# One layer of a hybrid attention and convolution trunk on eight cores: low parts of weights off GpSimd, four buffers for rows of x, exponentials behind the next projection's bank

## The chip, the cores and the metric

The kernel runs on the 8 cores of one Trainium2 chip as one program that each core executes on its own slice of the tokens; the cores do not talk to each other. The metric is the device time in microseconds of one execution, which is the time of the slowest core. Lower is better.

## The reference, cut to what matters

One layer over 2048 tokens of width 1024, in fp32. Attention is causal and windowed, three groups of four heads, with dilations 1, 4 and 16; beside it runs a gated convolution of width 3, and both are merged by sigmoid gates and projected once more.

```python
h = x * (1.0 + scale) + shift                      # scale, shift, gate from c
proj = h @ w_in[layer] + b_in[layer]
q, k, v, z_attn, u_x, g_b, g_c, z_conv, g_mix_a, g_mix_b = jnp.split(proj, split_pts, axis=-1)
...
o_attn = jnp.einsum('gbsh,gbshd->bshd', mix_w, jnp.stack(outs))   # groups (128,1),(512,4),(2048,16)
y_attn = (o_attn * jax.nn.silu(z_attn)) @ w_proj_attn[layer]
u = g_c * u_x
...                                                # conv = causal depthwise conv of width 3 over u
y_conv = (g_b * conv * jax.nn.silu(z_conv)) @ w_proj_conv[layer]
merged = jax.nn.sigmoid(g_mix_a) * y_attn + jax.nn.sigmoid(g_mix_b) * y_conv
sub = gate * (merged @ w_out[layer] + b_out[layer])
x = _layer_norm(DEEPNORM_ALPHA * x + sub, ln_g[layer], ln_b[layer])
```

## The kernel before, in words

Each core owns 256 tokens and reads 512 tokens of history. Features lie on partitions, so a projection is a tile of weights (128 x 1024, that is 8 blocks of 128 x 128) times the core's h.

**Three products for one.** An fp32 product is done as three products of the fp32r type. ScalarE rounds a tile of weights `w_raw` to `w_hi` (`round_w`, L997), and a subtraction makes the rest, `w_lo = w_raw - w_hi`, in the place of `w_raw` (`split_lo`, L488). TensorE then adds up high x high (L638), high x low part of h (L640) and low x high (L643), eight matmuls each. The order is by split number s. Of the 84 low parts, `on_pool` gives 21 to GpSimd (POOL): those of the eight ux tiles, and every fourth of the others; VectorE (DVE) does 63. Each of the two engines counts its own in a semaphore of its own.

**The order of the work** is written out by `plan()`: a list SEQ_PE of 198 items for TensorE. First the k-steps and the "ends" (q, k and v of the dilation-4 and -16 heads), then the "fills": the projections q, k, ux, gc, gb (three per convolution tile j, written ux5, gc5, gb5 for j = 5), v1, zc, za, ga, gm, and last pc, pa and out. Between the fills stand the steps of attention: qt0 to qt7 (the queries of the dilation-16 heads multiplied into key weights), S (scores), T (transposes of the probabilities), V (probabilities times x or v), X (a far V turned back, in two halves a and b). S0 to S7 are far tiles (dilation 16, `scores_of_far`, L747), which work on rows of x itself, not on projected keys; S8, S10, ... S22 are pairs of tiles of dilation 1 and 4 (`scores_of_pair`, L761 and L769). T comes three fills behind its S, V five, X six.

**All the other engines walk the same list** and do at each item what belongs to it, in order: ScalarE (ACT) copies a bank out, then rounds the tiles of `splits_after(n)`; DVE does its bank work, then the low parts of `splits_after(n)`. Five buffers of `w_hi`, five of pairs of `w_raw`, and three accumulator banks (`BANK_OF`) tie them together: a projection starts when the bank of three projections before has been copied out. For ux that is ACT's copy at L1149, for gc a DVE product at L1207 (u) that is followed by the convolution (L1416, L1421, and two of L1207 into xr), for gb a DVE product at L1207 (xr), for X half a ACT's four at L1130, for X half b DVE's four at L1398.

**Softmax of a score tile.** DVE adds the bias and takes the maximum (`bias_max`, L1285 to L1296); ACT takes the exponential (`soften`, L1003) and DVE inverts its sum (`invert`, L1300), both at the item right after S and ahead of that item's own work; ACT normalizes (L1009) one item later. Exponential and sigmoid need different tables in ACT, loaded by ACT_TABLE_LOAD.

**The loads** are all issued by SyncE (SP), in the order of a sorted list of jobs: weights (L538, a pair of tiles, 1 MB), x3t (the transposed rows of x for the far scores, L581, 0.5 MB each, two per score tile) and x3 (the rows for V, L583). x3t has two buffers, in `flow`; x3t r waits until the score tile that used its buffer is done, `S(r//2 - 1)`.

```python
jobs.append((POS["S", r // 2 - 1, 0] if r >= 2 else -1, 1, "x3t", r))
...
pe.wait_ge(x3t_sem[r], 16 * (a + 1))
```

Of the kernel before, what the change touches and what calls it, by code (L numbers as in the profile page):

```python
# [25 lines left out]
D = 1024  # L26
# [27 lines left out]
GW3 = D  # L54
I3 = OWN // DIL3
# [148 lines left out]
def on_pool(s):  # L204
    kind, t = TILES[SPLITS[s]][:2]
    if kind == "ks":
        return False
    if kind == "in" and T_UX <= t < T_GB:
        return True
    return kind == "in" and s % 4 == 0  # L210


ON_POOL = [on_pool(s) for s in range(len(SPLITS))]
# [22 lines left out]


def lo_count(s, pool):
    return sum(ON_POOL[x] == pool for x in range(s + 1))

# [39 lines left out]
def build(nc, w_all, w_ada_t, xt_ext, x3_t, x3, x_own, cols_h, consts_h, b_out, ln_g, ln_b, out):  # L280
# [4 lines left out]
    with ExitStack() as top:  # L285
        def sem(name):
            return top.enter_context(nc.semaphore(name))
# [39 lines left out]
        x3t_in = flow[:, 0:2 * D].rearrange("p (r k j) -> p r k j", r=2, k=KT)  # L327
        x3_in = flow[:, 2 * D:4 * D].rearrange("p (r d) -> p r d", r=2)
        gate_w = [xr[:].rearrange("p s n -> p (s n)")[:, KT * OWN:KT * OWN + D], gate_w3[:], flow[:, 2 * D:3 * D], flow[:, 3 * D:4 * D]]
# [79 lines left out]
        x3t_sem = [sem(f"x3t_in{r}") for r in range(2)]  # L409
# [3 lines left out]
        lo_dve, lo_pool = sem("lo_dve"), sem("lo_pool")  # L413
# [64 lines left out]
        def wait_lo(eng, t):  # L478
            s = split_no(t)
            eng.wait_ge(lo_pool if ON_POOL[s] else lo_dve, lo_count(s, ON_POOL[s]))  # L480

        def wait_item(eng, *key):
            eng.wait_ge(item_done, POS[key] + 1)

        def split_lo(eng, tt_op, s, done):
            t = TILES[SPLITS[s]]
            eng.wait_ge(hi_done, s + 1)
            tt_op(raw_tile(t, w_lo), raw_tile(t, w_raw), hi_tile(t).bitcast(F32), ALU.subtract).then_inc(done, 1)  # L488

# [26 lines left out]
        with nc.Block() as block:  # L516
            @block.sync
            def _(sp):
# [4 lines left out]
                for r in range(DIL3):  # L523
                    jobs.append((POS["S", r // 2 - 1, 0] if r >= 2 else -1, 1, "x3t", r))
                    jobs.append((POS["V", r // 2 - 1, 0] if r >= 2 else POS["q", 0, 0], 2, "x3", r))
# [40 lines left out]
                for frees, _, what, n in sorted(jobs):  # L566
# [13 lines left out]
                    if what == "x3t":  # L580
                        sp.dma_start(x3t_in[:, n % 2], x3_t[n]).then_inc(x3t_sem[n % 2], 16)  # L581
# [52 lines left out]
            def _(pe):
# [101 lines left out]
                def scores_of_far(a):  # L736
                    if a >= 2:
                        pe.wait_ge(biased, a - 1)
                    to = score[:, a % 2]
                    if a == 0:  # L740
                        pe.wait_ge(qt_act, KT)
                        pe.wait_ge(qt_dve, KT)
                    for r in range(2):
                        pe.wait_ge(x3t_sem[r], 16 * (a + 1))
                    for k in range(KT):
                        for r in range(2):
                            mm = nc.tensor.matmul(to[r * HEAD:(r + 1) * HEAD, 0:J3], qx[:, k, 2 * a + r], x3t_in[:, r, k],  # L747
                                                  start=(k == 0), stop=(k == KT - 1), skip_group_check=True)
                    return mm
# [231 lines left out]
            def _(act):  # L981
# [211 lines left out]
            def _(dve):  # L1193
# [431 lines left out]
```

## Time and profile before

| | us |
|---|---|
| median of 3 runs | 377.21 (376.09 to 395.12) |
| the profiled execution | 377.58 |
| its span on the slowest core, core 6 | 375.8 |
| spans of all cores | 370.4 to 375.8 |
| PE busy on core 6 | 351.8 (94%) |
| DVE busy | 252.9 (67%) |
| ACT busy | 203.9 (54%) |
| POOL busy | 62.2 (17%) |
| chain that ended last | PE 75%, DMA 11%, DVE 7% |

The span runs from a core's first instruction to its last; the profiled execution's own time is 1.8 us longer. In a timeline, a row gives start, length, engine, line, operation, and in brackets how long the engine stood idle just before and whose end released it. PEclk is the granted TensorE clock, 1.00 being the full one.

### The profile page before, as it was taken

The page shows a single profiled execution, that of the slowest core. Times are in us where ns is not written, and L with a number is a line of the kernel's source. Part 1 is how long each engine was busy: PE and PEld are TensorE (multiplying, and loading weights), DVE is VectorE, ACT ScalarE, POOL GpSimd, SP SyncE. Part 2 cuts the span into 40 slices and gives each one's busy share as a digit, 9 for nine tenths or more (in the row PEclk, how much of TensorE's full clock was granted, in tenths as well). Part 3 has the DMA queues.
Part 4 walks back from the last instruction along what each step waited for, and adds up shares of the span by engine and source line. Part 5 has one row for each costly group of instructions (what it writes and reads, how often), then busy time and mean ns, then how long its engine had stood idle before and what let it go on. Part 6 is the DMA issues. An engine that isn't in the chain of part 4 may idle for free.

```text
span 375.8 us, 7333 instructions; the slowest of 8 cores (370.4 to 375.8 us)
## 1 busy us (share of the span) xinstructions
PE 351.8 (94%) x2865; PEld 317.0 (84%) x2865; DVE 252.9 (67%) x447; ACT 203.9 (54%) x353; POOL 62.2 (17%) x34
## 2 busy tenths in 40 slices
PE   7779989999799999999889999999999999999991
PEld 6669879988788778787677779899999999999881
DVE  3877776754953247583858746576999936967867
ACT  2274749868533445554465645958647536442811
POOL 0111114222422022031222200201220220000000
PEclk9989999999999999999989999999999999999997
DMA  6999999956977999895735646355667597754002
GB/s 170 325 328 321 327 302 343 319 201 175 270 228 231 294 318 263 281 289 174 278 118 200 250 143 251 112 173 204 242 205 243 157 303 226 300 205 133 0 0 112
DMA packets 24136, 84.68 MB, mean 225 GB/s; under 512 B 2292, under 2 KB 3236, under 8 KB 23976
## 3 DMA queue, kind: packets, MB, share of 16 engines
q1 hardware_dynamic: 23960, 84.17, 68.9%
q8 instruction: 23, 0.38, 0.4%
q14 instruction: 9, 0.07, 0.1%
q10 hardware_dynamic: 144, 0.07, 0.1%
HBM read 83.15 MB, written 1.08 MB: 224 GB/s over the span
## 4 chain that ended last, share of the span: by engine, by line
PE 75%; DMA 11%; DVE 7%; ACT 2%; issue 2%; SPq 2%; DVEq 0%; ACTq 0%
PE acc L638 16%; PE acc L643 15%; PE acc L640 15%; DMA w_raw<-in_w_all 7%; PE score L747 4%; DMA flow<-in_x_t 4%; PE outp L799 3%; PE score L974 3%; PE acc L690 3%; PE acc L925 2%; DVE xr L1207 2%; PE outp L690 2%; PE score L690 2%; DVE wide L1207 1%; PE acc L912 1%
## 5 line engine op out<-in xcount | busy, mean ns | idle before, releaser
L488 DVE TENSOR_TENSOR w_lo<-w_raw,w_hi 128x1024 fp32r<-128x1024 f32 x63 | 84.6, 1351 | 46.7 <-ACT w_hi L997 46.1
L997 ACT CAST w_hi<-w_raw 128x1024 fp32r<-128x1024 f32 x83 | 85.9, 1047 | 54.7 <-DMA w_raw<-in_w_all 27.3
L488 POOL TENSOR_TENSOR w_lo<-w_raw,w_hi 128x1024 fp32r<-128x1024 f32 x21 | 51.6, 2458 | 190.8 <-ACT w_hi L997 190.8
L638 PE MATMUL acc<-h_hi,w_hi 128*128 128x256 f32 (+2 forms) x432 | 64.7, 292 | 1.9 <-ACTq L1151 1.8
L638 PEld LDWEIGHTS acc<-h_hi,w_hi 128*128 128x128 f32 x432 | 55.7, 190 | 10.0 <-issue 6.6
L643 PE MATMUL acc<-h_hi,w_lo 128*128 128x256 f32 (+2 forms) x432 | 62.2, 287 | 0.0
L640 PE MATMUL acc<-h_lo,w_hi 128*128 128x256 f32 (+2 forms) x432 | 62.0, 287 | 0.0
L643 PEld LDWEIGHTS acc<-h_hi,w_lo 128*128 128x128 f32 x432 | 57.1, 193 | 0.0
L640 PEld LDWEIGHTS acc<-h_lo,w_hi 128*128 128x128 f32 x432 | 56.9, 193 | 0.0
L1003 ACT ACTIVATE prob<-prob,neg_m 128x128 f32<-128x128 f32 (+2 forms) x24 | 10.9, 456 | 39.8 <-DVE neg_m L1296 39.8
L747 PE MATMUL score<-flow,wide 128*64 128x128 f32 x256 | 15.7, 276 | 3.0 <-DMA flow<-in_x_t 3.0
L627 POOL CAST h_lo<-lr 128x384 fp32r<-128x384 f32 x8 | 10.2, 1273 | 50.6 <-DVE lr L1204 50.6
L747 PEld LDWEIGHTS score<-flow,wide 128*64 128x64 f32 x256 | 13.9, 137 | 4.3 <-issue 4.2
L1207 DVE SCALAR_TENSOR_TENSOR xr<-u,cols,xr 128x256 f32<-128x256 f32 x16 | 16.0, 1000 | 0.6
L799 PE MATMUL outp<-flow,prob_t 128*64 128x512 f32 x64 | 15.5, 605 | 0.0
L690 PE MATMUL acc<-cv_hi,w_hi 128*128 128x256 f32 x48 | 9.2, 303 | 6.2 <-ACT cv_hi L1045 6.2
L690 PEld LDWEIGHTS acc<-cv_hi,w_hi 128*128 128x128 f32 x48 | 7.8, 200 | 8.2 <-ACT cv_hi L1045 5.0
L1398 DVE TENSOR_SCALAR wide<-acc,mod 128x128 f32<-128x128 f32 x32 | 10.9, 402 | 3.7 <-PE acc L912 3.6
L1165 ACT ACTIVATE wide<-acc,cols 128x256 f32<-128x256 f32 x16 | 7.5, 471 | 10.6 <-PE acc L643 10.6
L1130 ACT ACTIVATE wide<-acc,mod 128x128 f32<-128x128 f32 x32 | 12.0, 454 | 0.1
L1204 DVE TENSOR_TENSOR lr<-xr,cv_hi 128x768 fp32r<-128x768 f32 (+1 forms) x16 | 11.0, 686 | 0.7 <-ACT cv_hi L1045 0.6
L1207 DVE SCALAR_TENSOR_TENSOR u<-acc,cols,ux 128x258 f32<-128x258 f32 x8 | 3.9, 486 | 10.3 <-PE acc L643 10.2
(211 smaller groups left out, 601.5 us busy)
## 6 DMA issues: line engine op xcount, KB each, us to landing
w_raw<-in_w_all SPq DMA_DIRECT2D x40, 1024.0 KB, 7.1
flow<-in_x_t SPq DMA_DIRECT2D x16, 512.0 KB, 6.3
flow<-in_x SPq DMA_DIRECT2D x16, 512.0 KB, 5.9
wide<-in_w_ada_t SPq DMA_DIRECT2D x12, 512.0 KB, 13.8
flow<-in_w_ada_t SPq DMA_DIRECT2D x8, 512.0 KB, 10.2
w_raw<-in_w_all SPq DMA_DIRECT2D x7, 512.0 KB, 15.1
xr<-in_xt_ext SPq DMA_DIRECT2D x8, 384.0 KB, 12.6
xr<-in_w_ada_t SPq DMA_DIRECT2D x2, 512.0 KB, 4.4
```

The costliest lines, as they stand in the source:

```text
L488: tt_op(raw_tile(t, w_lo), raw_tile(t, w_raw), hi_tile(t).bitcast(F32), ALU.subtract).then_inc(done, 1)
L638: nc.tensor.matmul(to, w[0](k), x[0](k), start=(first and k == 0), stop=False, skip_group_check=True)
L640: nc.tensor.matmul(to, w[0](k), x[1](k), start=False, stop=False, skip_group_check=True)
L643: mm = nc.tensor.matmul(to, w[1](k), x[0](k), start=False, stop=(last and k == n - 1), skip_group_check=True)
L690: return nc.tensor.matmul(to, toks if u.values else w, w if u.values else toks, start=(first_of_bank and k == 0 and step == 0), stop=(k == ...
L747: mm = nc.tensor.matmul(to[r * HEAD:(r + 1) * HEAD, 0:J3], qx[:, k, 2 * a + r], x3t_in[:, r, k], start=(k == 0), stop=(k == KT - 1), skip_ ...
L799: mm = nc.tensor.matmul(outp[r * R3:(r + 1) * R3, half], pt[:, r * R3:(r + 1) * R3], x3_in[:, r, half * 512:(half + 1) * 512], start=True, ...
L974: mm = nc.tensor.matmul(y_ps[piece][:, 0:cols_n], toks, (hi, hi, lo)[step][:, first:first + cols_n], start=(k == 0 and step == 0), stop=(k ...
L997: nc.scalar.copy(hi_tile(t), raw_tile(t, w_raw)).then_inc(hi_done, 1)
L1130: nc.scalar.activation(px_rows(it.a, k), acc[:, BANK_OF[n], k * P:(k + 1) * P], ACT.Identity, scale=mod[:, k:k + 1], bias=mod[:, KT + k:KT ...
L1204: return nc.vector.tensor_tensor(o, a, b, op)
L1207: return nc.vector.scalar_tensor_tensor(out=o, in0=a, scalar=s, in1=b, op0=op0, op1=op1)
```

## The change

Three parts.

1. GpSimd makes no low parts any more. `on_pool`, `lo_count` and `split_lo` go; DVE makes all 84, counted by one semaphore `lo_done`.
2. x3t gets four buffers: the two in `flow`, a piece of `xr` behind the convolution's part, and `gate_w3`. x3t r is freed by `S(r//2 - 2)`, so two score tiles' rows are on the way at once. Loads 0, 1 and 3 have no condition and stand in the queue ahead of the first weights of the list; load 2 waits for the end of the v products and for all of the h copies on GpSimd.
3. Where a pair's S is followed by a fill, ACT's exponentials and DVE's inverses of that pair come after the fill's own bank work (and before its splits), not ahead of it. This is so for S8, S10, S12, S14, S18, S20 and S22 (S16 is followed by o3, which is no fill).

```diff
+X3T_ROOM = 4
...
-def on_pool(s):
-    kind, t = TILES[SPLITS[s]][:2]
-    if kind == "ks":
-        return False
-    if kind == "in" and T_UX <= t < T_GB:
-        return True
-    return kind == "in" and s % 4 == 0
...
+        x3t_in = [a.rearrange("p (k j) -> p k j", k=KT) for a in
+                  (flow[:, 0:D], flow[:, D:2 * D], xr[:].rearrange("p s n -> p (s n)")[:, KT * OWN:KT * OWN + D], gate_w3[:])]
...
-            eng.wait_ge(lo_pool if ON_POOL[s] else lo_dve, lo_count(s, ON_POOL[s]))
+            eng.wait_ge(lo_done, s + 1)
...
-                    jobs.append((POS["S", r // 2 - 1, 0] if r >= 2 else -1, 1, "x3t", r))
+                    jobs.append((POS["S", r // 2 - 2, 0] if r >= X3T_ROOM else POS["v2", 2, 0] if r == 2 else -1, 1, "x3t", r))
...
-                        sp.dma_start(x3t_in[:, n % 2], x3_t[n]).then_inc(x3t_sem[n % 2], 16)
+                        if n == 2:
+                            sp.wait_ge(nat_lo, KT)
+                        sp.dma_start(x3t_in[n % X3T_ROOM], x3_t[n]).then_inc(x3t_sem[n % X3T_ROOM], 16)
...
-                for n in range(len(SEQ_PE)):
-                    for s in splits_after(n):
-                        if ON_POOL[s]:
-                            split_lo(pool, nc.gpsimd.tensor_tensor, s, lo_pool)
...
-                    if before and before.kind == "S":
+                    late_exp = before and before.kind == "S" and before.a in PAIRS and it.kind in FILLS
+                    if before and before.kind == "S" and not late_exp:
                         for a in tiles_of(before):
                             soften(a)
...
+                    if late_exp:
+                        for a in tiles_of(before):
+                            soften(a)
                     for s in splits_after(n):
                         round_w(s)
...
-                    if not ON_POOL[s]:
-                        split_lo(dve, nc.vector.tensor_tensor, s, lo_dve)
+                    t = TILES[SPLITS[s]]
+                    dve.wait_ge(hi_done, s + 1)
+                    tt_op(raw_tile(t, w_lo), raw_tile(t, w_raw), hi_tile(t).bitcast(F32), ALU.subtract).then_inc(lo_done, 1)
...
+                    if late_exp:
+                        for a in scored:
+                            invert(a)
                     for s in splits_after(n):
                         split_w(s)
```

SP's queue, from the last pair of weights issued ahead of the sorted list on (w_raw is a pair of weight tiles; flow from in_x_t is x3t, flow from in_x is x3), before:

```order
L538 DMA w_raw<-in_w_all 128x2x1024
L581 DMA flow<-in_x_t 128x1024 x2
L538 DMA w_raw<-in_w_all 128x2x1024 x2
L583 DMA flow<-in_x 128x1024 x2
L538 DMA w_raw<-in_w_all 128x2x1024 x3
L581 DMA flow<-in_x_t 128x1024 x2
```

The same stretch of SP's queue now:

```order
L520 DMA w_raw<-in_w_all 128x2x1024
L565 DMA flow<-in_x_t 128x1024 x2
L565 DMA gate_w<-in_x_t 128x1024
L520 DMA w_raw<-in_w_all 128x2x1024 x2
L565 DMA xr<-in_x_t 128x1024
L567 DMA flow<-in_x 128x1024 x2
L520 DMA w_raw<-in_w_all 128x2x1024 x3
L565 DMA flow<-in_x_t 128x1024 x2
```

The two loads for S1 stood behind five pairs of weights; now one of them (into gate_w3) stands ahead of all five and one (into xr) ahead of the last three. The loads for S2 stand where those for S1 stood.

DVE around the start of qt (v from outp and turn are the copies of the v products; wide from score and outp are the copies of qt0, qt1, ...), before:

```order
L488 TENSOR_TENSOR w_lo<-w_raw,w_hi 128x1024 x2
L1380 COPY v<-outp 128x2x256 x2
L1383 COPY v<-turn 64x2x256 x2
L488 TENSOR_TENSOR w_lo<-w_raw,w_hi 128x1024
L1372 TENSOR_SCALAR wide<-score,mod 128x16x16 x2
L1372 TENSOR_SCALAR wide<-outp,mod 128x16x16 x2
```

The same stretch of DVE now:

```order
L1188 TENSOR_TENSOR w_lo<-w_raw,w_hi 128x1024 x2
L1367 COPY v<-outp 128x2x256 x2
L1370 COPY v<-turn 64x2x256 x2
L1188 TENSOR_TENSOR w_lo<-w_raw,w_hi 128x1024 x2
L1359 TENSOR_SCALAR wide<-score,mod 128x16x16 x2
L1188 TENSOR_TENSOR w_lo<-w_raw,w_hi 128x1024
L1359 TENSOR_SCALAR wide<-outp,mod 128x16x16 x2
```

Two low parts that GpSimd made now stand in DVE's order: one ahead of the copies of qt0, and one, of split 14, between the copies of qt0 and of qt1.

ACT from the copy of the turned far tile 6 on, at S10 and ux5 (prob_t is the copy of a T, the first wide that of a V; then exponentials, the copy of ux5, a rounding, normalizing, and the copies of X7a), before:

```order
L1017 COPY prob_t<-turn 128x128
L1124 COPY wide<-outp 128x4x128
L1003 ACTIVATE prob,den<-prob,neg_m 128x256 x2
L1149 ACTIVATE ux<-acc,cols 128x258
L997 CAST w_hi<-w_raw 128x1024
L1009 ACTIVATE prob<-prob,rden 128x256 x2
L1130 ACTIVATE wide<-acc,mod 128x128 x4
```

The same stretch of ACT now:

```order
L997 COPY prob_t<-turn 128x128
L1105 COPY wide<-outp 128x4x128
L1130 ACTIVATE ux<-acc,cols 128x258
L983 ACTIVATE prob,den<-prob,neg_m 128x256 x2
L977 CAST w_hi<-w_raw 128x1024
L989 ACTIVATE prob<-prob,rden 128x256 x2
L1111 ACTIVATE wide<-acc,mod 128x128 x4
```

The copy of ux5 has moved ahead of the two exponentials of S10.

## Rows read from the trace of the kernel before

**Rows 1.** The view of cores: span and mean granted TensorE clock of two cores.

```profile
core 2: 375.2 us, clock 0.986
core 6: 375.8 us, clock 0.984
```

**Rows 2.** The timeline of core 6: TensorE at S1 and S2, and SP.

```profile
101.91 1.97 PE L747 MATMUL score<-flow,wide 128*64 128x128 f32 x32 [2.15 <-DMA flow<-in_x_t]
...
110.75 1.97 PE L747 MATMUL score<-flow,wide 128*64 128x128 f32 x32 [0.86 <-DMA flow<-in_x_t]
...
93.87 0.82 SPq L581 DMA_DIRECT2D flow<-in_x_t  x2
```

**Rows 3.** Windows of core 6: length, busy PE PEld DVE ACT POOL, PEclk, DMA, GB/s.

```profile
74.00:78.00 4.00, 4.00 (x25) 3.75 (x24) 2.68 (x5) 2.15 (x3) 2.05 (x1) 1.00 1.03 352
178.00:212.00 34.00, 30.89 (x224) 25.28 (x223) 24.11 (x69) 20.55 (x51) 7.13 (x3) 0.95 0.55 206
...
262.00:342.00 80.00, 80.00 (x669) 79.97 (x668) 64.11 (x80) 42.67 (x56) 9.90 (x4) 1.00 0.69 227
```

**Rows 4.** The page's costliest groups: the low parts on DVE and POOL.

```profile
L488 DVE TENSOR_TENSOR w_lo<-w_raw,w_hi 128x1024 fp32r<-128x1024 f32 x63 | 84.6, 1351 | 46.7 <-ACT w_hi L997 46.1
...
L488 POOL TENSOR_TENSOR w_lo<-w_raw,w_hi 128x1024 fp32r<-128x1024 f32 x21 | 51.6, 2458 | 190.8 <-ACT w_hi L997 190.8
```

**Rows 5.** The timeline of core 6: POOL and DVE, the convolution and a low part.

```profile
178.79 2.40 POOL L488 TENSOR_TENSOR w_lo<-w_raw,w_hi 128x1024 fp32r<-128x1024 f32 x1 [8.49 <-ACT w_hi L997]
...
101.25 1.00 DVE L1207 SCALAR_TENSOR_TENSOR xr<-u,cols,xr 128x256 f32<-128x256 f32 x2
...
178.90 3.08 DVE L1207 SCALAR_TENSOR_TENSOR xr<-u,cols,xr 128x256 f32<-128x256 f32 x2
...
187.11 1.23 DVE L488 TENSOR_TENSOR w_lo<-w_raw,w_hi 128x1024 fp32r<-128x1024 f32 x1 [0.45 <-ACT w_hi L997]
```

**Rows 6.** The timeline of core 6: TensorE from V6 to o3.

```profile
182.19 1.94 PE L799 MATMUL outp<-flow,prob_t 128*64 128x512 f32 x8
...
185.30 0.70 PE L761 MATMUL score<-k,q 64*128 64x256 f32 x4 [1.17 <-DVE top_s L1292]
...
191.76 1.22 PE L638 MATMUL acc<-h_hi,w_hi 128*128 128x258 f32 x8 [1.82 <-ACTq L1151]
...
194.43 1.92 PE L643 MATMUL acc<-h_hi,w_lo 128*128 128x258 f32 x8
...
212.70 7.13 PE L925 MATMUL acc<-wide,w_raw 128*64 128x256 f32 x64
```

**Rows 7.** The timeline of core 6: ACT's copy of ux5.

```profile
191.21 0.45 ACT L1149 ACTIVATE ux<-acc,cols 128x258 f32<-128x258 f32 x1
```

**Rows 8.** The timeline of core 6: ACT's rounding of split 14, TensorE at qt4.

```profile
74.82 1.05 ACT L997 CAST w_hi<-w_raw 128x1024 fp32r<-128x1024 f32 x1 [0.92 <-DMA w_raw<-in_w_all]
...
80.27 0.39 PE L894 MATMUL score<-o_hi,w_hi 64*128 64x256 f32 x2 [0.67 <-ACT wide L1103]
```

**Rows 9.** The timeline of core 6: ACT at zc0, and TensorE at T22.

```profile
239.29 1.28 ACT L1155 ACT_TABLE_LOAD   x1
240.58 0.47 ACT L1155 ACTIVATE sg<-acc,cols 128x256 f32<-128x256 f32 x1
...
244.89 0.65 ACT L1017 COPY prob_t<-turn 128x256 f32<-128x256 f32 x2
...
247.62 0.60 PE L785 MATMUL turn<-consts,prob 128*64 128x128 f32 x4
```

**Rows 10.** The timeline of core 2: TensorE at S2, V6 and o3, ACT's rounding of split 14.

```profile
110.66 1.97 PE L747 MATMUL score<-flow,wide 128*64 128x128 f32 x32 [1.33 <-DMA flow<-in_x_t]
...
182.10 1.94 PE L799 MATMUL outp<-flow,prob_t 128*64 128x512 f32 x8
...
211.10 7.13 PE L925 MATMUL acc<-wide,w_raw 128*64 128x256 f32 x64
...
75.59 1.05 ACT L997 CAST w_hi<-w_raw 128x1024 fp32r<-128x1024 f32 x1 [0.17 <-ACT q L1072]
```

More of the change, by code:

```diff
@@ L202 @@
 HI = 5
-def on_pool(s):
-    kind, t = TILES[SPLITS[s]][:2]
-    if kind == "ks":
-        return False
-    if kind == "in" and T_UX <= t < T_GB:
-        return True
-    return kind == "in" and s % 4 == 0
-ON_POOL = [on_pool(s) for s in range(len(SPLITS))]
 NACC = 3
@@ L235, in kv_count @@
     return sum((it.kind in ("k", "v1")) for it in SEQ_PE[:n + 1])
-def lo_count(s, pool):
-    return sum(ON_POOL[x] == pool for x in range(s + 1))
 def freed_at(pair):
@@ L326, in build @@
         gate_w3 = sb("gate_w3", [P, GW3])
-        x3t_in = flow[:, 0:2 * D].rearrange("p (r k j) -> p r k j", r=2, k=KT)
         x3_in = flow[:, 2 * D:4 * D].rearrange("p (r d) -> p r d", r=2)
+        x3t_in = [a.rearrange("p (k j) -> p k j", k=KT) for a in
+                  (flow[:, 0:D], flow[:, D:2 * D], xr[:].rearrange("p s n -> p (s n)")[:, KT * OWN:KT * OWN + D], gate_w3[:])]
         gate_w = [xr[:].rearrange("p s n -> p (s n)")[:, KT * OWN:KT * OWN + D], gate_w3[:], flow[:, 2 * D:3 * D], flow[:, 3 * D:4 * D]]
@@ L408, in build @@
         cols_in, consts_in = sem("cols_in"), sem("consts_in")
-        x3t_sem = [sem(f"x3t_in{r}") for r in range(2)]
+        x3t_sem = [sem(f"x3t_in{r}") for r in range(X3T_ROOM)]
         x3_sem = [sem(f"x3_in{r}") for r in range(2)]
@@ L412, in build @@
         hi_done = sem("hi_done")
-        lo_dve, lo_pool = sem("lo_dve"), sem("lo_pool")
+        lo_done = sem("lo_done")
         mod_ready = sem("mod_ready")
@@ L479, in wait_lo @@
             s = split_no(t)
-            eng.wait_ge(lo_pool if ON_POOL[s] else lo_dve, lo_count(s, ON_POOL[s]))
+            eng.wait_ge(lo_done, s + 1)
         def wait_item(eng, *key):
             eng.wait_ge(item_done, POS[key] + 1)
[L485 to L488, printed above, removed]
         def token_view(a, dil):
@@ L743, in scores_of_far @@
                     for r in range(2):
-                        pe.wait_ge(x3t_sem[r], 16 * (a + 1))
+                        pe.wait_ge(x3t_sem[(2 * a + r) % X3T_ROOM], 16 * ((2 * a + r) // X3T_ROOM + 1))
                     for k in range(KT):
                         for r in range(2):
-                            mm = nc.tensor.matmul(to[r * HEAD:(r + 1) * HEAD, 0:J3], qx[:, k, 2 * a + r], x3t_in[:, r, k],
+                            mm = nc.tensor.matmul(to[r * HEAD:(r + 1) * HEAD, 0:J3], qx[:, k, 2 * a + r], x3t_in[(2 * a + r) % X3T_ROOM][:, k],
                                                   start=(k == 0), stop=(k == KT - 1), skip_group_check=True)
@@ L1354, in _ @@
                 for n, it in enumerate(SEQ_PE):
-                    if n and SEQ_PE[n - 1].kind == "S":
-                        for a in tiles_of(SEQ_PE[n - 1]):
+                    scored = tiles_of(SEQ_PE[n - 1]) if n and SEQ_PE[n - 1].kind == "S" else ()
+                    late_exp = scored and scored[0] in PAIRS and it.kind in FILLS
+                    if not late_exp:
+                        for a in scored:
                             invert(a)
@@ L1485, in _ @@
                         merged_lo(KT // 2 - 1)
+                    if late_exp:
+                        for a in scored:
+                            invert(a)
                     for s in splits_after(n):
```

## The prediction

> **What bounds the kernel now.** I read the view of cores first. Core 6 is the slowest with 375.8 us and core 2 close behind with 375.2, at nearly the same mean clock [rows 1]; so no core is held back by a slow die, and a gain must come in both. The page's busy shares say that TensorE is the bound: 94% on core 6, and the chain of waits runs through PE for 75%. A windows table shows where it is not: between 112 and 178 us and from 262 to 342 us PE has no idle time (80 busy of 80 in [rows 3]), while 178 to 212 us has 30.89 of 34 at a granted clock of 0.95. Whatever the change does to DVE or ACT in the full stretches is free as long as PE stays fed. So I listed PE's waits in a timeline: two at the second and third far scores, on a transfer of x [rows 2]; two in the dip, S10 on DVE's maximum and gc5 on the bank of ux5 [rows 6]; and small ones around qt4 [rows 8]. The change touches all of these.
>
> **Part 1, four buffers for x3t.** On core 6, S1 waits 2.15 us and S2 0.86 for the rows of x [rows 2]. S1's pair of loads is issued at 93.87, once S0 is done, and S1 starts at 101.91, 8.0 us later. In the new queue S1's loads stand ahead of weights that are issued long before, and S2's are issued where S1's were, about 94; with the same 8.0 us they land at 102, and S2 would start at about 107.7 (110.75 less the 3.0 of waits). Each later pair has one more score tile of lead. So both waits go: core 6 gains 3.0, core 2 1.3 (its S2 waits 1.33 [rows 10]; its S1 does not wait). This is the surest term. It is nothing at worst, if the transfers share a full queue, and not more than these waits.
>
> **Its price.** Loads 0, 1 and 3 now go ahead of the pair that holds split 14. In 74 to 78 us the DMA engines are full (share 1.03, 352 GB/s) [rows 3]; one more 0.5 MB load, 0.52 MB at 0.35 MB/us, is 1.5 us. On core 6 ACT's rounding of split 14 waits for exactly this transfer (0.92 before 74.82 [rows 8]), so it ends 1.5 later, near 77.4. Part 2 puts the low part of split 14 in front of DVE's copies of qt1, and the copies free the banks of later qt products; qt4 waits 0.67 already, for ACT's copy [rows 8]. The copies come late by at least 1.5 + 1.23 (a low part, [rows 5]) = 2.7, of which the slack of the queue of qt's and the present 0.67 take up most: I take 0.85 on core 6, between 0 (all covered) and 2.7 (none). On core 2 the same rounding waits for ACT's own q copy, not for the transfer [rows 10]: 0.1.
>
> **Part 2, low parts from POOL to DVE.** POOL's 21 took 2458 ns each; DVE's take 1351 in the mean [rows 4], and 1.23 where nothing disturbs them [rows 5]. So DVE gets 21 x 1.23 = 25.8 us more work. It gets something back: the pair of convolution taps takes 1.00 at 101.25, and 3.08 at 178.90, where POOL makes a low part from 178.79 to 181.19; DVE stands still until POOL is done, 2.08 us [rows 5]. The mean of DVE's own low parts, 0.12 above 1.23, over 63 gives back 7.6 more. DVE is busy 64.11 of 80 us in the full stretch of 262 to 342, where POOL makes four [rows 3]: 4 x 1.23 = 4.9 more, 69 of 80, so PE covers it there and the cost is nothing. Where the term lands is the dip.
>
> **The dip, V6 to o3.** From 182.19 to 212.70 core 6 takes 30.51 us [rows 6], core 2 from 182.10 to 211.10 29.00 [rows 10]. The same instructions run in both; the difference of 1.51 is the clock: after its wait of 1.82, core 6 runs part of gc5 at the lower clock, 1.2 in place of 2.4 GHz (its last eight matmuls take 1.92, its first eight 1.22; granted clock 0.95 over the window [rows 3, 6]). Now the waits.
> - S10 waits 1.17 for the maximum of the pair S8, which DVE makes behind the stalled taps. The stall goes (2.08), and a low part of 1.23 that was POOL's comes in: 0.85 earlier, so 0.32 stays.
> - gc5 waits 1.82 for the bank of ux5: ACT copies it out at 191.21 [rows 7], behind both exponentials of S10. Part 3 puts the copy first. The wait goes, and with it what I take to be the cause of the lower clock.
> - What is late next: the low parts of ux6 and ux7 (splits that were POOL's) stand ahead of X6b's copies and of the pair S12's biases, which I put at 0.2 for S14; and ACT's copies of X7a, now behind the late exponentials, at 0.5 for gc6. Both are estimates from the row lengths in the new order; each could be 0, or one rounding of 1.05 [rows 8] if the low part has to wait for it.
>
> Work without waits is 30.51 - 1.17 - 1.82 - 1.51 = 26.0 on core 6 and 29.00 - 2.99 = 26.0 on core 2, if its waits are core 6's. With 0.32 + 0.2 + 0.5 the stretch takes 27.0: core 6 gains 3.5, core 2 2.0. Bounds: 4.5 and 3.0 if nothing new waits; 0.4 and -1.1 if three low parts each wait out a rounding (3 x 1.05 = 3.1 less).
>
> **Part 3 elsewhere.** For S22 the late exponentials come behind zc0's sigmoid, so ACT changes tables to sigmoid, back to exponential, and again: two loads more, 1.28 each [rows 9]. T22 starts at 247.62, 2.08 after ACT's copies that it needs are done (244.89 + 0.65). 2 x 1.28 = 2.56 more than fills that slack: 0.5 at most, 0 if the other orders give ACT something back; I take 0.2. In the trace the sigmoid follows at 240.58, 1.29 after the start of the load, so a load costs its own length and no more [rows 9]. The Trainium skill ("ScalarE: Activation LUTs", section "What ACT_TABLE_LOAD costs") counts a drain of about 1380 ns beside each load; by it the two would cost 2 x 2.66 = 5.3 us and T22 would be late by 3.2, which is a rival below.
>
> **Sum.** Core 6: 375.8 - 3.0 + 0.85 - 3.5 + 0.2 = 370.35. Core 2: 375.2 - 1.3 + 0.1 - 2.0 + 0.2 = 372.2, and it becomes the slowest. The profiled execution's time is 1.8 above its span (377.58 to 375.8), giving 374.0 against 377.58; the median of the runs shown is 0.4 lower than the profiled execution, so I state 373.6 against 377.2, 1.0% faster. About 2% (7.5 us) is what a measurement of this kernel can tell from no change, so this counts as the same.
>
> **Rivals.**
> - *DVE becomes the limit in the dip.* For it: DVE's low part there waited for ACT already (0.45 before 187.11 [rows 5]), and three more come; against it: the taps' stall is as large as a low part and a half. The dip then gains nothing: core 2 375.2 - 1.3 + 0.1 + 0.2 = 374.2, with 1.8 and -0.4: 375.6.
> - *x3t is not late for want of a buffer but of bandwidth.* For it: the DMA engines are full at 74 to 78 us [rows 3]; against it: the load is issued only when S0 is done. S2 then still waits: core 2 373.5, core 6 373.35, time 374.9.
> - *A change of tables holds ACT for twice the load.* Against it stands the 1.29 us of rows 9. Two extra loads take 2 x 2.56 = 5.1, T22 is late by 5.1 - 2.1 = 3.0 in place of 0.2: core 2 375.0, time 376.4. It is the case of the page named above.
> - *Slower: DVE taken in order holds what stands behind a low part.* POOL could stand idle 190.8 us for ACT's roundings [rows 4] and held nobody up; DVE cannot: a low part whose rounding is not there holds the next copies, biases and banks. Place: the low parts of the ux and gc tiles in the dip. Price: each of three waits a rounding and does its own work, (1.05 + 1.23) x 3 = 6.8, on top of a dip that keeps its lower clock and its two waits: core 6 375.8 - 3.0 + 0.85 + 6.8 + 0.2 = 380.65, time 382.0. It decides from the point where more than 3.0 of new waits stand in the dip, since part 1 gives 3.0 on that core.
> - *Faster within the forecast's kind:* the charges (0.85, 0.32, 0.2, 0.5, 0.2) don't come: core 2 375.2 - 1.3 - 3.0 = 370.9, time 372.3; this is the lower end of the forecast's own range.
>
> **How the numbers follow.** Chances: the forecast with its better end 0.63 (own range 372.3 to 375.2), DVE the limit 0.17, bandwidth 0.06, tables 0.05, slower 0.09. No case worked out reaches below 369.7, so faster by over 2% gets 0.06, for a wait that I have missed in core 2; slower by over 2% (above 384.8) 0.03; the rest, 0.91, is within 2%. Runs of one kernel differ by some 1.5 us (376.09 to 377.58), so the range goes 2 below the best case, to 370.3; above, it takes in the tables and most of what lies between them and the slower case: 378.3.
>
> **What would show it.** In the new profile: S1 and S2 follow without a wait on x, and S1's loads are issued before 75 us; POOL idle after its last copy of h; the taps at 1.0 each time; gc5 without a wait on ACT; V6 to o3 in 27 us with no lower clock; qt3 or qt4 waiting up to 1 us on DVE; ten table loads, T22 at most 0.5 late. It would be wrong if S10 or S14 waits over a microsecond for DVE, if ux or gc low parts on DVE show idle time ahead of them for a rounding while PE waits, or if core 2 stays above 374.

## The result

The changed kernel takes 372.91 us (median of 4 runs, 372.59 to 373.22), the kernel before 377.02 beside it; the ratio is 0.9895, with a 95% interval of 0.9858 to 0.9933. That is 1.0% faster, clear of the measurement and within 2%; the forecast was 373.6. The profiled execution took 373.14, its span is 371.3 on core 7. In some of the runs below one die or part of it had a lower granted clock in most executions; there no ratio is given, and stages are read from the other cores alone, called the cores read.

The view of cores after, to be held against [rows 1]:

```profile
core 2: 367.3 us, clock 0.990
core 3: 370.6 us, clock 0.989
...
core 6: 367.6 us, clock 0.989
core 7: 371.3 us, clock 0.994
```

Cores 2 and 6 lost 7.9 and 8.2 us, and core 7, which was among the quick ones, is now the last. To see where, I cut each core's span at the first matmul of qt0, S0, S2, V6 and o3, before and after:

| us | core 2 | core 6 | core 7 |
|---|---|---|---|
| start to qt0 | 70.17, 66.44 | 68.65, 66.41 | 67.85, 66.64 |
| qt0 to S0 | 23.20, 23.63 | 23.21, 23.93 | 23.20, 24.11 |
| S0 to S2 | 17.29, 15.74 | 18.89, 15.74 | 16.18, 15.73 |
| S2 to V6 | 71.44, 71.44 | 71.44, 71.44 | 71.63, 72.84 |
| V6 to o3 | 29.00, 26.69 | 30.51, 26.70 | 28.99, 26.71 |
| o3 to end | 164.09, 163.35 | 163.09, 163.35 | 163.23, 165.31 |

S0 to S2 and V6 to o3, two stages that the change aims at, came out alike in all eight cores (15.73 to 15.74 and 26.69 to 26.71). The qt stage, qt0 to S0, grew by 0.1 to 3.3. The first row moved too, though ahead of qt0 the change does no more than move one low part (split 8) to DVE and add one load of 0.5 MB. Core 7 got two waits, one at V1 and one at pc4; the one at pc4 core 3 has too. Part of core 2's first row is the clock: in the kernel before, TensorE waits 2.12 at 54.22, and behind it the windows view (columns as in [rows 3]) has a granted clock of 0.57:

```profile
54.00:58.00 4.00, 3.78 (x17) 3.59 (x18) 3.61 (x6) 2.86 (x4) 1.90 (x1) 0.57 0.99 325
```

**Part 1.** The two loads for S1 are issued at 55.63 and 64.11 on core 6, where they were issued at 93.87 [rows 2]. S1 and S2 stand without a bracket, so TensorE waits for neither:

```profile
55.63 0.49 SPq L565 DMA_DIRECT2D gate_w<-in_x_t  x1
...
64.11 0.44 SPq L565 DMA_DIRECT2D xr<-in_x_t  x1
...
98.16 0.32 PE L727 MATMUL score<-xr,wide 128*64 128x128 f32 x1
...
106.08 1.97 PE L727 MATMUL score<-flow,wide 128*64 128x128 f32 x32
```

**The dip.** TensorE on core 6 from V6 to o3, against [rows 6]:

```profile
177.52 1.94 PE L779 MATMUL outp<-flow,prob_t 128*64 128x512 f32 x8
...
179.68 0.70 PE L741 MATMUL score<-k,q 64*128 64x256 f32 x4 [0.23 <-DVE top_s L1277]
...
195.10 0.70 PE L741 MATMUL score<-k,q 64*128 64x256 f32 x4 [0.59 <-DVE top_s L1277]
...
199.64 1.24 PE L618 MATMUL acc<-h_hi,w_hi 128*128 128x258 f32 x8 [0.20 <-ACTq L1114]
...
204.22 1.95 PE L905 MATMUL acc<-wide,w_raw 128*64 128x256 f32 x16
```

S10 waits 0.23 where it waited 1.17, gc5 no longer waits and nothing runs at the lower clock. What is late next is S14 on DVE (0.59), then gc6 on the bank of X7a (0.20). DVE and ACT on the same core, against [rows 5] and [rows 7]:

```profile
174.23 1.00 DVE L1191 SCALAR_TENSOR_TENSOR xr<-u,cols,xr 128x256 f32<-128x256 f32 x2
175.27 1.23 DVE L1188 TENSOR_TENSOR w_lo<-w_raw,w_hi 128x1024 fp32r<-128x1024 f32 x1
...
186.59 1.23 DVE L1188 TENSOR_TENSOR w_lo<-w_raw,w_hi 128x1024 fp32r<-128x1024 f32 x1 [0.77 <-ACT w_hi L977]
...
191.67 1.23 DVE L1188 TENSOR_TENSOR w_lo<-w_raw,w_hi 128x1024 fp32r<-128x1024 f32 x1
...
183.49 0.48 ACT L1130 ACTIVATE ux<-acc,cols 128x258 f32<-128x258 f32 x1 [0.66 <-PE acc L623]
```

The taps take 1.00 for two, and the low part follows at once; before, the same pair took 3.08 beside GpSimd. The other two low parts, at 186.59 and 191.67, were GpSimd's before; they now stand ahead of DVE's biases and maxima of the pair S12, for which S14 waits. DVE does wait for a rounding ahead of the first of them (0.77), as the slower rival had it, but PE waits 0.59 behind both, not 6.8. ACT now waits for PE ahead of ux5's copy, not PE for ACT. The page's group of low parts, against [rows 4], shows what DVE got back on the way:

```profile
L1188 DVE TENSOR_TENSOR w_lo<-w_raw,w_hi 128x1024 fp32r<-128x1024 f32 x84 | 101.8, 1223 | 53.6 <-ACT w_hi L977 52.8
```

84 at 1223 ns in place of 63 at 1351: DVE's busy time rose by 2.1 us only (255.0 from 252.9), for 25.8 of added work.

**The qt stage.** Core 6 and, behind it, core 5, against [rows 8]: ACT's rounding of split 14, DVE's low part of it, and TensorE at qt3.

```profile
74.23 1.05 ACT L977 CAST w_hi<-w_raw 128x1024 fp32r<-128x1024 f32 x1 [2.54 <-DMA w_raw<-in_w_all]
...
75.32 1.23 DVE L1188 TENSOR_TENSOR w_lo<-w_raw,w_hi 128x1024 fp32r<-128x1024 f32 x1 [2.52 <-ACT w_hi L977]
...
77.77 0.39 PE L874 MATMUL outp<-o_hi,w_hi 64*128 64x256 f32 x2 [1.14 <-issue]
...
75.20 1.05 ACT L977 CAST w_hi<-w_raw 128x1024 fp32r<-128x1024 f32 x1 [3.19 <-DMA w_raw<-in_w_all]
...
78.82 0.39 PE L874 MATMUL outp<-o_hi,w_hi 64*128 64x256 f32 x2 [2.24 <-issue]
```

The rounding starts 7.82 after qt0 on core 6 (74.23 less 66.41); before it was 6.17 (74.82 less 68.65). That is 1.65 later, where the forecast had 1.5. DVE stands 2.52 us in front of the copies of qt1, and qt3, which uses the same bank, waits. ACT makes the other half of those copies, and they stand behind the same rounding, in ACT's order. On core 5 qt0 to S0 takes 26.49, 3.3 more than before, and the windows view (columns as in [rows 3]) shows that a wait is not all of it:

```profile
74.00:78.00 4.00, 2.58 (x22) 2.13 (x20) 1.72 (x3) 2.69 (x5) 0.00 (x0) 1.00 0.99 348
78.00:82.00 4.00, 3.18 (x27) 2.90 (x28) 3.39 (x8) 2.86 (x6) 0.00 (x0) 0.74 0.97 334
82.00:86.00 4.00, 4.00 (x21) 4.00 (x20) 0.39 (x1) 0.42 (x1) 0.00 (x0) 0.84 0.20 80
```

After the wait of 2.24 the granted clock is 0.74 and 0.84 for 8 us, so part of it runs at 1.2 in place of 2.4 GHz: some 4 x 0.26 + 4 x 0.16 = 1.7 us. With the wait, less the 0.67 that stood at qt4 before [rows 8], that is 3.3.

**The tables.** ACT on core 6 at zc0 and zc1, against [rows 9]:

```profile
229.97 1.28 ACT L1136 ACT_TABLE_LOAD   x1
231.27 0.47 ACT L1136 ACTIVATE sg<-acc,cols 128x256 f32<-128x256 f32 x1
231.76 1.28 ACT L983 ACT_TABLE_LOAD   x1
233.05 0.46 ACT L983 ACTIVATE prob<-prob,neg_m 128x192 f32<-128x192 f32 x1
...
235.70 1.28 ACT L1136 ACT_TABLE_LOAD   x1
236.99 0.47 ACT L1136 ACTIVATE sg<-acc,cols 128x256 f32<-128x256 f32 x1
```

Where the kernel before had one load [rows 9] there are three, and the function of each starts 1.29 to 1.30 after the load began. T20 to T22 takes 4.75 us where it took 4.55.

**Core 7, the slowest now.** TensorE at V1 and pc4, SP, ACT and DVE ahead of pc4:

```profile
124.82 1.94 PE L779 MATMUL outp<-flow,prob_t 128*64 128x512 f32 x8 [1.33 <-DMA flow<-in_x]
...
323.92 1.22 PE L618 MATMUL acc<-cv_hi,w_hi 128*128 128x256 f32 x8 [1.69 <-DVE wide L1188]
...
296.54 0.30 SPq L577 DMA_DIRECT2D gate_d<-c_row  x1
305.64 0.33 SPq L579 DMA_DIRECT2D wide<-gate_d  x1
306.01 30.08 SPq L520 DMA_DIRECT2D w_raw<-in_w_all  x7
...
316.22 2.00 ACT L977 CAST w_hi<-w_raw 128x1024 fp32r<-128x1024 f32 x2 [3.69 <-DMA w_raw<-in_w_all]
...
317.31 1.23 DVE L1188 TENSOR_TENSOR w_lo<-w_raw,w_hi 128x1024 fp32r<-128x1024 f32 x1 [3.89 <-ACT w_hi L977]
...
319.91 1.22 DVE L1188 TENSOR_TENSOR wide<-wide 128x1024 f32<-128x1024 f32 x1
321.17 2.36 DVE L1191 SCALAR_TENSOR_TENSOR wide<-wide 128x1024 f32<-128x1024 f32 x2
323.45 0.42 DVE L1188 TENSOR_TENSOR wide<-acc,wide 128x256 f32<-128x256 f32 x1
```

SP issues the write of the gate row at 296.54 and waits 9 us until it has landed; then it issues the read back and, at 306.01, the next pair of weights, which lands at 316.2. DVE, in order, waits for its rounding, then does the gate's own 3.6 us, and only then frees pc1's bank at 323.9, for which pc4 waits 1.69. Core 3 has the same wait (1.86). The kernel before had it in three cores (1.71, 0.74, 0.97), not in its slowest.

### The profile page after: what moved, and what is told of

The parts are those of the page before. It is cut to its first block, busy times and chain, and to the rows that moved or that the text cites. A ratio compares the mean times of both kernels' runs of the same rounds, so it can differ in the third digit from the quotient of the medians.

```text
span 371.3 us, 7336 instructions; the slowest of 8 cores (367.3 to 371.3 us)
## 1 busy us (share of the span) xinstructions
PE 349.4 (94%) x2865; PEld 314.2 (85%) x2865; DVE 255.0 (69%) x468; ACT 206.2 (56%) x355; POOL 9.6 (3%) x13
## 4 chain that ended last, share of the span: by engine, by line
PE 58%; DMA 21%; DVE 10%; ACT 4%; issue 3%; SPq 3%; DVEq 0%; ACTq 0%
DMA w_raw<-in_w_all 16%; PE acc L618 13%; PE acc L623 12%; PE acc L620 12%; PE score L727 4%; PE outp L779 3%; PE score L954 3%; DMA flow<-in_x 3%; DMA gate_d<-c_row 2%; PE acc L905 2%; ACT w_hi L977 2%; DVE w_lo L1188 2%; DVE wide L1191 2%; PE outp L804 1%; PE outp L954 1%
## 5 line engine op out<-in xcount | busy, mean ns | idle before, releaser
L1188 DVE TENSOR_TENSOR w_lo<-w_raw,w_hi 128x1024 fp32r<-128x1024 f32 x84 | 101.8, 1223 | 53.6 <-ACT w_hi L977 52.8
L623 PE MATMUL acc<-h_hi,w_lo 128*128 128x256 f32 (+2 forms) x432 | 61.3, 284 | 0.0
L623 PEld LDWEIGHTS acc<-h_hi,w_lo 128*128 128x128 f32 x432 | 56.3, 191 | 0.0
L670 PE MATMUL acc<-cv_hi,w_hi 128*128 128x256 f32 x48 | 8.9, 294 | 6.0 <-ACT cv_hi L1025 5.8
L670 PEld LDWEIGHTS acc<-cv_hi,w_hi 128*128 128x128 f32 x48 | 7.2, 188 | 8.3 <-ACT cv_hi L1025 5.4
L618 PE MATMUL acc<-cv_hi,w_hi 128*128 128x256 f32 x64 | 9.1, 284 | 1.7 <-DVE wide L1188 1.7
L1285 DVE RECIPROCAL rden<-den 128x1 f32<-128x1 f32 x24 | 3.9, 163 | 9.7 <-ACT prob L983 9.4
L611 POOL CAST h_lo<-lr 128x384 fp32r<-128x384 f32 x8 | 9.1, 1139 | 49.4 <-DVE lr L1188 49.4
L989 ACT ACTIVATE prob<-prob,rden 128x128 f32<-128x128 f32 (+2 forms) x24 | 10.0, 448 | 0.2
L779 PEld LDWEIGHTS outp<-flow,prob_t 128*64 128x64 f32 x64 | 4.0, 136 | 7.2 <-issue 5.7
L618 PEld LDWEIGHTS acc<-cv_hi,w_hi 128*128 128x128 f32 x64 | 8.2, 191 | 1.9 <-DVE wide L1188 1.9
```

The costliest lines, as they stand in the source:

```text
L618: nc.tensor.matmul(to, w[0](k), x[0](k), start=(first and k == 0), stop=False, skip_group_check=True)
L623: mm = nc.tensor.matmul(to, w[1](k), x[0](k), start=False, stop=(last and k == n - 1), skip_group_check=True)
L670: return nc.tensor.matmul(to, toks if u.values else w, w if u.values else toks, start=(first_of_bank and k == 0 and step == 0), stop=(k == ...
L779: mm = nc.tensor.matmul(outp[r * R3:(r + 1) * R3, half], pt[:, r * R3:(r + 1) * R3], x3_in[:, r, half * 512:(half + 1) * 512], start=True, ...
L1188: return nc.vector.tensor_tensor(o, a, b, op)
```

## The experiments

Each ran beside the kernel before on the same chip. "Stages" are those of the table above, in the cores of the profiled execution.

**Part 1 alone.** The kernel before with the x3t lines of the diff.

```diff
+X3T_ROOM = 4
...
+                    jobs.append((POS["S", r // 2 - 2, 0] if r >= X3T_ROOM else POS["v2", 2, 0] if r == 2 else -1, 1, "x3t", r))
```

> The kernel before with part 1 alone (four buffers for x3t, loads 0, 1 and 3 early). My theory, that the gains are local waits that add up: S1 and S2 start without a wait on x in every core, so S0 to S2 takes 15.7 us (before 16.1 to 18.9); V6 to o3 stays at 29.0, or 30.5 where the clock falls; qt0 to S0 grows by 0 to 1 from 23.2, since split 14's rounding is 1.6 late but its low part is still GpSimd's. Ratio to before 0.995 to 0.999. Rival, that x3t is late for want of bandwidth: S1 or S2 still waits by more than 0.3 in cores 2 and 6, ratio 1.00.

Ratio 0.9986 (0.9949 to 1.0023), no difference that can be measured. S0 to S2 is 15.73 to 15.75 in all eight cores, without a wait, so the rival of bandwidth falls; qt0 to S0 is 23.20 to 23.32; V6 to o3 29.0 in four cores and 30.6 in four. So the buffers do what they should, and the time does not show it: the slowest core, 7, had the lower clock in the dip (30.58) and 1.52 at pc4, and neither is this part's. The price of part 1 alone in the qt stage is at most 0.1, though split 14's rounding starts up to 7.83 after qt0 here too.

**Part 2 alone.** All low parts on VectorE.

```diff
 def on_pool(s):
+    return False
```

> The kernel before with part 2 alone (all low parts on VectorE). My theory: the convolution's two taps take 1.0 each time instead of up to 3.1, S10's wait falls from 1.17 to about 0.25, gc5's wait of 1.8 on ux5's copy stays, V6 to o3 takes 28.3 (29.8 where the clock falls); qt0 to S0 23.2 to 23.7; ratio 0.996 to 0.999. Rival, that VectorE becomes the limit in the dip: V6 to o3 stays at 29.0 or grows, S14 waits over 1 us, ratio 1.000 to 1.015.

Ratio 0.9936 (0.9898 to 0.9973). V6 to o3 is 27.9 in four cores and 29.4 in the four with the lower clock, 1.1 less than before in both kinds, where 0.7 was expected; qt0 to S0 is 23.2. On core 2 gc5's wait is as it was, and the lower clock behind it; S10's has fallen from 1.18 to 0.23:

```profile
180.14 0.70 PE L756 MATMUL score<-k,q 64*128 64x256 f32 x4 [0.23 <-DVE top_s L1287]
...
186.61 1.22 PE L633 MATMUL acc<-h_hi,w_hi 128*128 128x258 f32 x8 [1.83 <-ACTq L1146]
```

The rival, VectorE as the new limit, falls. The whole time gained more than the 1.1 of the dip and more than the 0.996 to 0.999 expected. In the profiled execution the waits at S1 and S2 were shorter too (0 to 1.2), which the code of this part does not touch; where the rest of the gain comes from is not shown.

**Part 3 alone.** The late exponentials.

```diff
+                    if late_exp:
+                        for a in tiles_of(before):
+                            soften(a)
```

> The kernel before with part 3 alone (late exponentials). My theory: gc5 no longer waits and no core falls to the lower clock there, S10's 1.17 stays, V6 to o3 takes 27.2 to 27.5 in every core, where before it took 29.0 to 30.6; two table loads more, T22 at most 0.5 late; ratio 0.993 to 0.997. Rival, that the wait only moves to the next bank: gc6 or S12 waits 1 us or more, V6 to o3 28.5 or more.

Ratio 0.9937 (0.9902 to 0.9971). V6 to o3 is 26.81 to 26.84 in all eight cores, better than expected and within 0.15 of the whole change, though S10 still waits for the taps that GpSimd stalls:

```profile
178.17 1.94 PE L799 MATMUL outp<-flow,prob_t 128*64 128x512 f32 x8
...
181.28 0.70 PE L761 MATMUL score<-k,q 64*128 64x256 f32 x4 [1.18 <-DVE top_s L1296]
...
204.99 3.24 PE L925 MATMUL acc<-wide,w_raw 128*64 128x256 f32 x28
...
174.87 3.09 DVE L1211 SCALAR_TENSOR_TENSOR xr<-u,cols,xr 128x256 f32<-128x256 f32 x2
```

So parts 2 and 3 do not add up in the dip: 1.1 and 2.2 alone, 2.3 together. With part 3 in place, what part 2 gives S10 (1.18 to 0.23) is taken again at S14 (0.59) and gc6 (0.20), neither of which waits here.

**Parts 1 and 3, GpSimd keeping its low parts,** twice.

> The kernel before with parts 1 and 3, GpSimd keeping its 21 low parts. If part 2 adds nothing once part 3 is there (part 3 alone brought V6 to o3 to 26.82, all three together to 26.70), the stages come out as qt0 to S0 23.2, S0 to S2 15.74, V6 to o3 26.8, and the ratio to before is 0.985 to 0.988, as with split 14 moved and below the changed kernel. If part 2 is worth what it was alone (0.9936), this is 0.989 to 0.993.

> Parts 1 and 3 alone once more, GpSimd keeping its 21 low parts. Theory: part 2 gives 0.1 in the dip and costs up to 3 in the qt stage, so this is as fast as the changed kernel or up to 1 us faster: ratio 0.984 to 0.990, qt0 to S0 23.2 to 23.9. If taking GpSimd out is worth what it was alone (0.9936), this is 0.990 to 0.995.

In the cores read, six in the first and four in the second, S0 to S2 is 15.7 and V6 to o3 26.8 to 26.9. So part 2 adds 0.1 in the dip once part 3 is there. qt0 to S0 is 23.2 to 23.5 in eight of these cores, but 23.8 and 23.9 in two, where split 14's rounding starts 8.3 and 8.4 after qt0. On core 2 of the first run DVE's copies of qt1 are done long before, at 74.1; ACT's, behind its rounding, end at 76.5, and qt3 starts then:

```profile
74.41 1.05 ACT L1001 CAST w_hi<-w_raw 128x1024 fp32r<-128x1024 f32 x1 [3.10 <-DMA w_raw<-in_w_all]
...
76.64 0.39 PE L898 MATMUL outp<-o_hi,w_hi 64*128 64x256 f32 x2 [0.43 <-issue]
```

So a transfer that is late enough costs by itself, through ACT's order. What the low part in DVE's order adds is read where the rounding is equally late: with a start 7.83 after qt0, qt0 to S0 is 23.29 on core 2 of part 1 alone and 23.93 on core 6 of the changed kernel. By the stages, then, part 2 takes more in the qt stage than the 0.1 that it adds in the dip; whether the whole time is better without it was not settled by time.

**Split 14 behind qt4.** The changed kernel, with the rounding and low part of split 14 moved on ACT and DVE.

```diff
-NOT_SOONER = {KT + 2: POS["q", 2, KA - 1], KT + 4: POS["v2", 2, 0]}
+NOT_SOONER = {KT + 2: POS["q", 2, KA - 1], KT + 4: POS["v2", 2, 0], KT + 6: POS["qt", 4, 1]}
```

> The changed kernel with split 14's rounding and low part taken behind qt4's copies, not ahead of qt1's. If part 1's price is this low part in VectorE's order behind a late transfer, qt3's wait (0.8 to 2.2 us in the changed kernel's cores) falls under 0.3, qt0 to S0 takes 22.6 to 23.3 in all cores (23.3 to 26.5 in the changed kernel), ratio to before 0.985 to 0.989 (the changed kernel: 0.9895). If the transfers themselves hold the qt stage, or q's and k's own tiles, the wait stays and the ratio is 0.989 to 0.990.

Ratio 0.9851 (0.9803 to 0.9898), median 371.35. qt0 to S0 is 23.20 to 23.24 in all cores, as before the change. The interval overlaps that of the changed kernel, which ran on another chip, so it is the stage that shows the price gone, not the time. On core 5, DVE's copies of qt1 come straight behind those of qt0, and the low part at 82.34:

```profile
72.87 1.16 DVE L1359 TENSOR_SCALAR wide<-score,mod 128x256 f32<-128x256 f32 x2
73.86 1.13 DVE L1359 TENSOR_SCALAR wide<-outp,mod 128x256 f32<-128x256 f32 x2
...
82.34 1.22 DVE L1188 TENSOR_TENSOR w_lo<-w_raw,w_hi 128x1024 fp32r<-128x1024 f32 x1 [0.93 <-ACT w_hi L977]
```

**x3t's load 3 behind the v products.** The changed kernel, with the transfer moved and the order kept.

```diff
-... else POS["v2", 2, 0] if r == 2 else -1, 1, "x3t", r))
+... else POS["v2", 2, 0] if r >= 2 else -1, 1, "x3t", r))
```

> The changed kernel with x3t's load 3 behind the v products, as load 2, so that two loads and not three go ahead of split 14's pair of weights. Theory: the price in the qt stage needs both the transfer and the low part in VectorE's order; without the third load split 14's rounding starts 1.6 earlier, 6.2 after qt0, qt3's wait falls by 1 or more and qt0 to S0 is 23.2 to 23.6. If the order alone made it, qt0 to S0 stays at 23.3 to 26.5. S1's loads still land in time: S0 to S2 15.74. Ratio 0.985 to 0.989.

qt0 to S0 is 23.20 to 23.21 in the four cores read, S0 to S2 15.73 to 15.75. Split 14's rounding starts 5.6 after qt0 on core 0 and waits 0.33 for its weights:

```profile
71.92 1.05 ACT L977 CAST w_hi<-w_raw 128x1024 fp32r<-128x1024 f32 x1 [0.33 <-DMA w_raw<-in_w_all]
```

The last run takes the order away, this one the late transfer, and with either the price is gone. Part 2 alone shows none of it, and part 1 without part 2 up to 0.7 where the rounding starts later than 8 us after qt0. It is the pair: a transfer that comes late, and copies that stand behind it, in ACT's order and, since part 2, for longer in DVE's.

**The gate's round trip behind the next weights.** The changed kernel, with SP's wait for the gate row moved behind one pair of weights.

```diff
                 jobs.append((POS["gate", 0, 0] + 1, 5, "gate", 0))
+                jobs.append((POS["gate", 0, 0] + 2, 6, "gate back", 0))
...
                         sp.dma_start(gate_d, gate_t).then_inc(gate_out, 16)
+                    if what == "gate back":
                         sp.wait_ge(gate_out, 16)
```

> The changed kernel with SyncE's wait for the round trip of the gate row taken behind the next pair of weights. Theory: the waits of 0.5 to 1.9 ahead of pc4 in some cores come of that pair, held 9 us in SyncE's queue; then that pair is issued 6 to 9 us earlier, pc4 waits nowhere, o3 to end is 163.1 to 163.5 in all cores (163.3 to 165.7 in the changed kernel), ratio to before 0.984 to 0.988. Rival: the wait is VectorE's own work on the gate row (1.2 and 2.4 us) ahead of pc2's product, whenever the weights come; then pc4 still waits up to 1.9 in some cores, ratio 0.989 to 0.990.

PE waits for DVE at pc4 in no core, so the rival, DVE's own work on the gate row, falls: that work is still there. But o3 to end is 163.3 to 163.5 in five cores only. It is 163.9 in core 7, and 164.5 and 165.3 in cores 1 and 3, with waits of 0.87 and 1.67 near 310 on a bank that ACT frees; on core 3 ACT had waited 6.2 for an earlier pair of weights. Part 1 alone has such waits too, of 0.6 to 0.7 in three cores. The wait at pc4 is explained; the end is not free of waits on slow transfers.

**Both moves.**

> The changed kernel with both moves, split 14 behind qt4 and the gate's round trip behind the next weights: qt0 to S0 23.2, o3 to end 163.1 to 163.5, so qt0 to end is 300.4 to 300.6 in every core, and what is left of the spread is the k-steps'. Ratio to before 0.979 to 0.985, under both kernels. By the rival on pc4, as the run with split 14 moved, 0.985.

Its two shortest executions took 370.31 and 370.55; the six shortest of the kernel before beside it 374.33 to 376.78. qt0 to S0 is 23.2 to 23.3 and o3 to end 163.4 to 163.9 in all eight cores. SP on core 7, against the three rows above:

```profile
293.95 0.30 SPq L578 DMA_DIRECT2D gate_d<-c_row  x1
296.63 0.37 SPq L521 DMA_DIRECT2D w_raw<-in_w_all  x1
301.90 0.34 SPq L581 DMA_DIRECT2D wide<-gate_d  x1
```

**No late exponentials at zc0.** The changed kernel, with S22 left as before, in the order of ACT and of DVE.

```diff
-late_exp = before and before.kind == "S" and before.a in PAIRS and it.kind in FILLS
+late_exp = before and before.kind == "S" and before.a in PAIRS and it.kind in FILLS and it.kind != "zc"
```

> The changed kernel with S22's exponentials ahead of zc0's sigmoid again, so two table loads fewer. Theory: T20 to T22 goes back from 4.75 to 4.55 us and o3 to end from 163.3 to 163.1 in cores without a wait at pc4; the total moves by 0.2, less than the interval. If a change of tables held ScalarE for twice the load's 1.28, the gain would be 2.8.

T20 to T22 is back at 4.55, o3 to end 163.2 to 163.4 in the four cores without a wait at pc4. The ratio, 0.9957 (0.9923 to 0.9991), comes from another chip than the changed kernel's and has waits of 0.7 to 1.9 at pc4 in four cores; it says nothing on a term of 0.2. Core 0 waits 1.51 at qt3, the granted clock behind it is 0.80 and 0.78 over two windows of 4 us, and its qt0 to S0 is 25.82: the price of core 5 above, once more. At zc0 ACT on core 3 has one load, behind the exponentials:

```profile
230.45 1.28 ACT L1136 ACT_TABLE_LOAD   x1
```

**The changed kernel again, and all three moves together.**

> The changed kernel once more, for the stages beside the next three on one chip: qt0 to S0 23.3 to 26.5, S0 to S2 15.74, V6 to o3 26.70, o3 to end 163.3 or, with a wait at pc4, up to 165.7. If the wait of far V1 on its rows of x (1.33 in one core) is the change's, it comes again in several cores; if it is chance of the transfers, in none to two. Ratio to before 0.986 to 0.993.

> The changed kernel with three moves: split 14 behind qt4, the gate's round trip behind the next weights, S22's exponentials ahead of zc0's sigmoid. Stages: qt0 to S0 23.2, S0 to S2 15.74, V6 to o3 26.70, o3 to end 163.1 to 163.6. By the sum of the stages it is 0.9 to 2 us under the changed kernel, ratio 0.980 to 0.986.

The changed kernel shows qt0 to S0 of 23.2 to 24.1 in the cores read and no wait at V1, so the 1.33 on core 7 comes and goes between executions; part 2 alone, part 3 alone and parts 1 and 3 have such a wait of 0.2 to 1.1 in some cores too. With all three moves the cores read take 23.2, 15.7 and 26.7 in their stages, as expected. From o3 to the end they take 163.2 in two cores and 164.6 in two that had stretches at a granted clock of 0.81 there. In all they take 366.8 to 368.8, where the changed kernel beside it takes 368.3 to 370.2; as the cores read of both have such stretches, this difference is not a clean measure.

## Why the prediction was right, and where it was not

- **Part 1, 3.0 on core 6 and 1.3 on core 2.** S0 to S2 shrank by 3.15 and 1.55. Right, and shown by part 1 alone. The rival of bandwidth falls: with four buffers no core of the changed kernel waits for x3t.
- **Its price, 0.85 on core 6, 0.1 on core 2, 2.7 at most.** Core 6 paid 0.72, core 2 0.43, and core 5 3.3, beyond the bound. The mechanism was the one named, the third load and the order on DVE, and both halves were taken away alone. The forecast did not count ACT's half of the copies, which stands behind the same rounding. The bound left out that a long wait of PE can also cost clock, as gc5's did in the kernel before.
- **The dip, 3.5 and 2.0, 27.0 us after.** Measured 3.8 and 2.3, 26.7 after. The three waits that are left sum to 1.02, as forecast, but by luck: S10 has 0.23 for 0.32, S14 0.59 for 0.2, gc6 0.20 for 0.5. The 0.3 of difference is in the work without waits, 25.7 and not 26.0. The forecast shared the gain between parts 2 and 3, and part 3 alone does all but some 0.12 of it. The step that gave S10's stall a value of 0.85 beside the rest was wrong in that sense.
- **The lower clock goes with gc5's wait.** Shown over the profiles: with the wait, four of eight cores fall in each of the kernel before, part 1 alone and part 2 alone; without it (part 3 alone, the changed kernel, split 14 moved, both moves), none of 32. But a wait of that length does not decide it: S1's 2.15 on core 6 [rows 2] and pc4's 1.86 on core 3 of the changed kernel had no lower clock behind them.
- **Two table loads, 0.2.** Measured 0.20 from T20 to T22. By the trace a load costs its own 1.28, and its function begins 1.29 to 1.30 after the load does; that does not agree with the drain of some 1380 ns that the Trainium skill ("ScalarE: Activation LUTs", section "What ACT_TABLE_LOAD costs") puts beside each switch.
- **"Core 2 becomes the slowest" was wrong,** and so the way to 373.6. Core 2 came in 4.9 under its 372.2, and 3.7 of that is the way to qt0, which the forecast took as fixed. It is no gain of the change: qt0 starts at 66.5 to 70.2 in the kernel before, 65.0 to 67.0 with part 1 alone, and 65.8 to 70.0 with part 3 alone, which changes nothing ahead of it. In the kernel before, core 2 had waited 2.12 there and then run at a granted clock of 0.57 for 4 us (the row below the table of stages), which is 1.7 of the 3.7. The slowest core was one that had little to gain from part 1, with 1.33 at V1, which comes and goes, and 1.69 at pc4. The forecast summed one core's terms; the time is the worst of eight cores, each with waits of its own that come and go, and that the two agree to 0.7 us is partly luck.
- **The slower rival** had its mechanism: DVE did hold copies behind a low part, in the qt stage. In the dip, where it was placed, the low parts cost 0.59 of PE's time at S14 and not 6.8, since DVE waited 0.77 for a rounding and not a whole one each time, and two waits of PE were gone. The other rival, DVE as the limit in the dip, fell with part 2 alone.

## What to carry to other kernels

Cut the span of every core at the same few instructions before comparing two kernels: a stage that reads 26.69 to 26.71 in all eight cores tells of a 0.1 us edit what the slowest core's total, moved by waits of 1 to 2 us that come and go, cannot. Two fixes of neighbouring waits need not add up: test each alone, for here the smaller one gave 0.1 in place of 1.1 once the larger was there. And when work moves from an idle engine to one taken in order, list what stands behind it there, and whether an input of it may come late; move it behind the copies that others wait for.

## What the runs showed of the hardware

- A GpSimd subtraction over 128 x 1024 held DVE's operation on two tensors until it was done: the first of the two taps began 0.11 after it and ended 0.28 after its end, and the pair took 3.08 us in place of 1.00. DVE's own low parts fell from 1351 to 1223 ns in the mean when GpSimd made none.
- A wait of TensorE of 1.8 us at gc5 was followed by the lower clock in half the cores, at 1.4 to 1.6 us of cost; one of 2.24 and one of 1.51 at qt3 were too, but others of 1.3 to 2.15 us, at S1, S2, qt3 and pc4, were not.
- The write of an 8 x 128 row to memory took 9 us until SP could go on (296.54 to 305.64), with 1 MB transfers in flight; in the other cores of the changed kernel it took 6.9 to 9.8, and 10.2 to 12.1 in the kernel before.
